# Rotary key columns of the paged rows in a tile of their own, two pages turned by one transpose, low part of the rotary queries on both partition halves

### What does this kernel compute?

```python
def one_seq(args):
    pt, qs, cn, krn = args
    c_all = jnp.concatenate([cache_c[m, pt].reshape(n_past, KV_RANK), cn], axis=0)
    kr_all = jnp.concatenate([cache_kr[m, pt].reshape(n_past, ROPE_DIM), krn], axis=0)
    k = mla_keys(c_all, kr_all, w_uk, g_kn)     # latent @ w_uk, the rotary part appended, normed per head
    s = jnp.einsum('qhd,thd->hqt', qs, k) * ATTN_SCALE
    p = jax.nn.softmax(jnp.where(mask[None], s, -jnp.inf), axis=-1)
    o_lat = jnp.einsum('hqt,tr->qhr', p, c_all)
    return jnp.einsum('qhr,rhd->qhd', o_lat, w_uv)
```

### What was edited?

The 64 rotary columns leave the row tile: `ROWS` has 257 columns a page instead of 321, and `KRS`, a new tile, has 64 columns a page without gaps. Two pages of `KRS` lie side by side, so one transpose of 128 columns, made for the even page, puts the rotary part of the even page on partitions 0 to 63 and that of the odd page on 64 to 127. For the odd page no rotary transpose is made; its ScalarE copy reads the same block of the bank again. VectorE writes the low part of the page's own half over the other half of the `CTH` block, on either side according to the page's parity. Since the high part now stands in either half, both halves of the rotary queries' low part `QL` hold values: a subtraction of 64x512 takes the place of a memset of 64x512. The first wait of TensorE for `qz_split` is lowered to the latent part, and GpSimd waits for all three subtractions. The transfers of the first sequence's pages are ordered by when their memory comes free, now separately for the two tiles.

```diff
-    ROW = KV + 1 + ROPE
-    ROWS = m.at("ROWS0", A0 + 4032, [PAGES, ROW]), m.at("ROWS1", A0 + 13016, [PAGES, ROW])
+    ROW = KV + 1
+    KRS = m.at("KRS0", A0 + 4032, [PAGES, ROPE]), m.at("KRS1", A0 + 13016, [PAGES, ROPE])
+    ROWS = m.at("ROWS0", A0 + 5056, [PAGES, ROW]), m.at("ROWS1", A0 + 14040, [PAGES, ROW])
...
-    def rows_sp(sp, s, i=0, pages=range(PAGES)):
+    def rows_sp(sp, s, i=0, pages=range(PAGES), rope=range(PAGES)):
...
-            sp.dma_start(ROWS[u][:, p:p + 1, KV + 1:ROW], a["cache_kr"][bass.ds(page, 1), :, :].rearrange("o t r -> t o r")).then_inc(rows_in[u][p // 8], 16)
+            if p in pages:
+                sp.dma_start(ROWS[u][:, p:p + 1, 0:KV], a["cache_c"][bass.ds(page, 1), :, :].rearrange("o t r -> t o r")).then_inc(rows_in[u][p // 8], 16)
+            if p in rope:
+                sp.dma_start(KRS[u][:, p:p + 1, :], a["cache_kr"][bass.ds(page, 1), :, :].rearrange("o t r -> t o r")).then_inc(rows_in[u][p // 8], 16)
...
-            ready = [p for p in range(PAGES) if min(((p + 1) * ROW - 1) // T, H - 1) == h]
-            rows_sp(sp, 0, pages=ready)
+            freed = lambda start, n: [p for p in range(PAGES) if min((start + (p + 1) * n - 1) // T, H - 1) == h]
+            rows_sp(sp, 0, pages=freed(PAGES * ROPE, ROW), rope=freed(0, ROPE))
...
-            kr = ROWS[u][:, half * 8:half * 8 + 8, KV + 1:ROW]
+            kr = KRS[u][:, half * 8:half * 8 + 8, :]
...
         pool.wait_ge(uk_ok, 3)
-        pool.wait_ge(qz_split, 2)
+        pool.wait_ge(qz_split, 3)
...
-        for k, c in enumerate((0, P, ROW - P)):
-            mm = pe.transpose(bank(6)[:, k * P:(k + 1) * P], row[:, p, c:c + P], IDENT)
+        for k in range(KV_T):
+            mm = pe.transpose(bank(6)[:, k * P:(k + 1) * P], row[:, p, k * P:(k + 1) * P], IDENT)
+        if p % 2 == 0:
+            mm = pe.transpose(bank(6)[:, KV:KV + P], KRS[s % 2][:, p:p + 2, :].rearrange("p a r -> p (a r)"), IDENT)
         mm.then_inc(row_t, 1)
...
-        dve.tensor_tensor(CTH[u][0:ROPE, rope], bank(6, slice(ROPE, P))[:, rope], CTH[u][ROPE:P, rope].bitcast(F32), ALU.subtract).then_inc(row_lo, 1)
+        own = slice(u * ROPE, (u + 1) * ROPE)
+        other = slice(ROPE - u * ROPE, P - u * ROPE)
+        dve.tensor_tensor(CTH[u][other, rope], bank(6, own)[:, rope], CTH[u][own, rope].bitcast(F32), ALU.subtract).then_inc(row_lo, 1)
...
-        pe.wait_ge(qz_split, 2)
+        pe.wait_ge(qz_split, 1)
...
-        dve.memset(rope(QL)[0:64].bitcast(F32), 0.0).then_inc(qz_zero, 1)
         dve.wait_ge(qz_hi, 1)
         dve.tensor_tensor(QL[:, 0:KV_T].rearrange("p k s c -> p k (s c)"), QA[:].rearrange("p k s h q -> p k (s h q)"), QH[:, 0:KV_T].rearrange("p k s c -> p k (s c)").bitcast(F32), ALU.subtract).then_inc(qz_split, 1)
-        dve.wait_ge(qz_zero, 1)
+        dve.wait_ge(qz_hi, 2)
+        dve.tensor_tensor(rope(QL)[0:64], QRS[0:64].rearrange("p s h q -> p (s h q)"), rope(QH)[0:64].bitcast(F32), ALU.subtract).then_inc(qz_split, 1)
         dve.wait_ge(qz_hi, 3)
         dve.tensor_tensor(rope(QL)[64:128], QZT[64:128, :], rope(QH)[64:128].bitcast(F32), ALU.subtract).then_inc(qz_split, 1)
```

More of the change, by code:

```diff
@@ L1442, in program @@
     qz_hi = stage_sem("attention", "qz_hi")
-    qz_zero = stage_sem("attention", "qz_zero")
     qz_split = stage_sem("attention", "qz_split")
@@ L1488, in program @@
     QUERY_COL = (0, 1088)
-    def rows_sp(sp, s, i=0, pages=range(PAGES)):
+    def rows_sp(sp, s, i=0, pages=range(PAGES), rope=range(PAGES)):
         u = s % 2
-        for p in pages:
+        for p in range(PAGES):
+            if p not in pages and p not in rope:
+                continue
             e = s * PAGES + p
@@ L1496, in rows_sp @@
             page = sp.value_load(at, min_val=0, max_val=POOL - 1)
-            sp.dma_start(ROWS[u][:, p:p + 1, 0:KV], a["cache_c"][bass.ds(page, 1), :, :].rearrange("o t r -> t o r")).then_inc(rows_in[u][p // 8], 16)
-            sp.dma_start(ROWS[u][:, p:p + 1, KV + 1:ROW], a["cache_kr"][bass.ds(page, 1), :, :].rearrange("o t r -> t o r")).then_inc(rows_in[u][p // 8], 16)
+            if p in pages:
+                sp.dma_start(ROWS[u][:, p:p + 1, 0:KV], a["cache_c"][bass.ds(page, 1), :, :].rearrange("o t r -> t o r")).then_inc(rows_in[u][p // 8], 16)
+            if p in rope:
+                sp.dma_start(KRS[u][:, p:p + 1, :], a["cache_kr"][bass.ds(page, 1), :, :].rearrange("o t r -> t o r")).then_inc(rows_in[u][p // 8], 16)
     def first_rows_sp(sp):
```

### What does the profiler show before the change?

The page is one execution under the profiler, slowest core; times in us unless marked ns, Lnnn a source line. Parts: engine busy times, 40 slices in busy tenths (PEclk is TensorE's granted clock), DMA queues, the critical chain, the costliest instruction groups (busy, mean ns, idle before and its releaser), DMA issues.

```text
span 3095.8 us, 69590 instructions
## 1 busy us (share of the span) xinstructions
PE 2983.4 (96%) x29055; PEld 2869.3 (93%) x29055; DVE 2121.1 (69%) x2689; ACT 1356.8 (44%) x2418; POOL 716.2 (23%) x557
## 2 busy tenths in 40 slices
PE   8999999999999999999999999999899998999999
PEld 8999997589999989999999999999888887999999
DVE  6977866656666663878777887864446655578976
ACT  4433434455555543344343443434445544334432
POOL 1322210410000002113321232430145443212321
PEclk9999999999999999999999999999899999999999
DMA  3323222111111202222222323212000001223222
GB/s 117 98 93 96 82 66 72 37 36 35 36 48 50 69 15 69 82 87 94 92 82 78 96 84 99 96 55 99 19 10 13 16 18 41 82 69 96 89 89 85
DMA packets 78975, 208.24 MB, mean 67 GB/s; under 512 B 25505, under 2 KB 42274, under 8 KB 63714
## 3 DMA queue, kind: packets, MB, share of 16 engines
q1 hardware_dynamic: 78690, 204.16, 20.8%
HBM read 198.63 MB, written 5.49 MB: 66 GB/s over the span
## 4 chain that ended last, share of the span: by engine, by line
PE 86%; DVE 7%; ACT 4%; issue 2%; POOL 1%; DMA 0%; POOLq 0%; DVEq 0%; ACTq 0%; SPq 0%
PE PS L469 25%; PE PS L285 23%; PE PS L1589 11%; PE PS L2479 7%; PE PS L2187 5%; PE PS L642 5%; PE PS L1570 1%; PE PS L1616 1%; DVE WL L269 1%; PE PS L2167 1%; DVE DOWN L771 1%; PE PS L1213 1%; DVE WL L435 1%; PE PS L1214 1%; PE PS L1232 1%
## 5 line engine op out<-in xcount | busy, mean ns | idle before, releaser
L408 POOL TENSOR_TENSOR WLF<-RAW 128x512 f32<-128x512 f32 x72 | 94.1, 1307 | 980.1 <-PE PS L285 657.7
L264 ACT ACTIVATE WH<-RAW 128x1536 fp32r<-128x1536 f32 (+3 forms) x112 | 171.4, 1530 | 324.3 <-PE PS L285 196.7
L269 DVE TENSOR_TENSOR WL<-RAW,WH 128x1536 fp32r<-128x1536 f32 (+3 forms) x113 | 217.8, 1928 | 118.5 <-ACT WH L264 118.5
L1589 PE MATMUL PS<-UKMH,CTH 128*128 128x384 f32 (+1 forms) x768 | 269.1, 350 | 0.8 <-POOL RQL L1532 0.8
L469 PE MATMUL PS<-XH,WH 128*128 128x288 f32 x864 | 255.0, 295 | 8.3 <-DVE M L510 8.3
L469 PE MATMUL PS<-XH,WL 128*128 128x288 f32 x864 | 255.3, 296 | 0.0
L1663 DVE TENSOR_REDUCE SS<-SQ 128x4 f32<-128x512 f32 x256 | 173.5, 685 | 119.2 <-ACT SQ L1648 117.2
L469 PE MATMUL PS<-XL,WH 128*128 128x288 f32 x864 | 254.7, 295 | 0.0
L1589 PE MATMUL PS<-UKMH,CTL 128*128 128x384 f32 (+1 forms) x768 | 252.4, 329 | 0.0
L1648 ACT ACTIVATE SQ<-PS 128x384 f32<-128x384 f32 (+1 forms) x384 | 172.3, 455 | 131.8 <-PE PS L1589 131.8
L285 PE MATMUL PS<-HH,WH 128*128 128x288 f32 x1056 | 225.3, 295 | 1.1 <-DVE WL L269 1.1
(11 more groups left out here) (636 smaller groups left out, 9091.6 us busy)
## 6 DMA issues: line engine op xcount, KB each, us to landing
RAW<-in_w SPq DMA_DIRECT2D x113, 1024.0 KB, 4.9
RAW<-in_w SPq DMA_DIRECT2D x48, 768.0 KB, 4.9
ROWS<-in_cache_c SPq DMA_DIRECT2D x128, 128.0 KB, 2.0
RAW<-in_w SPq DMA_DIRECT2D x16, 512.0 KB, 4.4
ROWS<-in_cache_kr SPq DMA_DIRECT2D x128, 32.0 KB, 1.8
RAW<-in_w SPq DMA_DIRECT2D x8, 384.0 KB, 3.2
X<-in_x SPq DMA_DIRECT2D x4, 576.0 KB, 7.3
out_y<-X SPq DMA_DIRECT2D x8, 288.0 KB, 2.3
```

The lines of the kernel that those rows point to most:

```text
L264: act.activation(WH[n % 2][:, 0:cols], RAW[n % 2][:, 0:cols], ACT.Copy).then_inc(rounded, 1)
L269: dve.tensor_tensor(WL[n % 2][:, 0:cols], RAW[n % 2][:, 0:cols], WH[n % 2][:, 0:cols].bitcast(F32), ALU.subtract).then_inc(item_split, 1)
L1589: mm = pe.matmul(out[:, 0:c1 - c0], c[u][:, x], w, start=t == 0, stop=t == 5)
```

### How long did it take before?

| | before |
|---|---|
| median of three runs | 3096.01 us (3094.02 to 3097.51) |
| span of the profiled execution | 3095.8 us |
| TensorE busy | 2983.4 us, 96% |
| VectorE busy | 2121.1 us, 69% |
| ScalarE busy | 1356.8 us, 44% |
| GpSimd busy | 716.2 us, 23% |
| first and last transpose of a page | at 629.6 and 1131.6 us of the span |
| mean granted TensorE clock | 0.983 of full speed |

### What happened to the run time?

About level: a run takes 0.22% less time than it did.

The changed kernel takes 3089.95 us in the median against 3097.17 us for the kernel before on the same chips, a ratio of 0.9978 with a 95% interval from 0.997 to 0.9985. So it is faster by 0.22%, or 6.8 us by the ratio, and the interval reaches from 4.6 to 9.3 us; the two medians differ by 7.2 us. Two of its thirteen executions took 4133 and 9521 us, for a reason that no trace here shows, and are left out of the ratio.

A forecast was written before the change was run, and what follows sets the result against it. TensorE, busy nearly without a gap, was taken to set the time. Transposes' 6.4 us less a fifth left 5.1 us; 0.7 us at the start made 5.8, put at 6.2: 3089.8 us, range 3086.5 to 3094.0.

The forecast's parts named there:

- a sum of 5.8 us raised to 6.2 us: Whole kernel: 5.1 us from the pages plus 0.7 us at the stage's start, put at 6.2 us for possibly dearer transposes.
- 0.10 us for a transpose: TensorE, odd pages: three transposes take 0.30 us, so one is worth about 0.10 us and the 64 dropped 6.4 us.
- A fifth of the gain lost in the waits for VectorE: Pages where TensorE waits for VectorE: fewer transposes mostly lengthen the wait, so a fifth of 6.4 us is lost.
- The 5.1 us predicted for the pages: Pages: what is left of the 64 transposes' 6.4 us after a fifth is taken as lost in waits.
- nearer 11 us in 17: Waits for VectorE's subtraction ahead of the transposes: 21.6 us in 34 entries counts matmuls and weight loads, so about half.
- 0.7 us at the start of the stage: Start of the stage: the lowered wait takes the second query subtraction, 0.69 us, off TensorE's path, saving 0.7 us.
- "VectorE's work for a page stays as it was": Pages where TensorE waits: VectorE's work per page is unchanged, so a shorter run of transposes mostly makes the wait longer.
- The 0.4 us added to the sum: Transposes: 0.10 us is a lower reading, one could be nearer 0.14 us, so 5.8 us was put at 6.2 us.
- The way to the slower side: VectorE's rotary subtraction, 0.29 us, might take twice as long changing partitions: 12.4 us lost, near 3103 us; slower had chance 0.04.

### Why the time fell to where the prediction put it, and which of its terms was missing

**The measured outcome and its cause.** The changed kernel takes 3089.95 us against 3097.17 us, 0.9978 of it (0.997 to 0.9985), and in the traces the changed stage is 7.9 us shorter. The main cause is the 64 dropped transposes: left out of the kernel before with nothing else changed, they shorten the pages by 5.05 us (493.33 to 488.28 us from the third page to the last). The second cause is VectorE, 2.1 us, and the third the earlier start, 0.7 us. The three sum to 7.9 us. The prediction was 3089.8 us, from a sum of 5.8 us raised to 6.2 us. That its number is met to 0.15 us is in part luck: it took 6.2 us off a median of 3096.01 us, and the measured fall is 7.2 us from 3097.17 us. The sum lacked one term of 2.1 us, and 0.4 us added for another reason stood in for a part of it.

**0.10 us for a transpose: right.** The prediction priced each of the 64 dropped transposes at 0.10 us. It was read from the start of three transposes to the start of the matmul behind them, 0.30 us. With the third one gone an odd page is 0.10 to 0.12 us shorter on the 46 pages that can be compared and that no wait follows. With all transposes put back into the changed kernel these pages return to their length of before within 0.02 us. The 273 ns that the rows give as a transpose's duration would have promised 17.5 us.

**A fifth of the gain lost in the waits for VectorE: right in mechanism and size.** TensorE may turn the next page only when VectorE has read the bank, and the prediction held that a shorter run of transposes there only lengthens the wait. With only the transposes dropped, the wait ahead of page 4 of a sequence grew from 0.56 to 0.67 us and the two pages took 4.24 us as before; the same holds for page 6. Two of the eight odd pages in seven of eight sequences give nothing, 14 of 64. Page 1 of the first sequence gave nothing either: it took 6.17 us in the changed kernel with and without its third transpose. The fifth was taken by estimate and not counted off the pages. The 5.1 us predicted for the pages were 5.05. The prediction also read the waits for VectorE ahead of the transposes as nearer 11 us in 17; TensorE's matmul rows, one by one, have 17 of them with 9.1 us in all, of which 5.3 us lie ahead of pages 4 and 6. Its sum did not use that number.

**0.7 us at the start of the stage: right.** The lowered wait was to take one query subtraction off TensorE's path. TensorE's first matmul with the queries came 3.00 us behind the stage's first, not 3.73 us. With the lowered wait alone in the kernel before it was 3.01 us, and what follows kept its distance to it.

**"VectorE's work for a page stays as it was": wrong, and this is the missing term.** The prediction put nothing for VectorE in the sum. In the changed kernel the wait ahead of page 4 is 0.49 us, not the 0.67 us of the dropped transposes alone, and pages 3 to 4 take 4.06 us, not 4.24; pages 5 to 6 gain 0.11 to 0.14 us likewise. That is about 0.30 us in each of seven sequences, 2.1 us. VectorE's latent subtraction on an odd page starts 0.87 us after the start of the 0.95 us reciprocal ahead of it; before it was 0.985 us, and it stays so with the transposes dropped and nothing else changed. Two runs separate the parts of the change. With the new tile, the new queries and the new waits, but the rotary part always on the same partitions, the subtraction starts after 0.985 us and pages 3 to 4 take 4.24 us. With the old tile and the rotary part changing sides, they are 0.87 and 4.07 us. So neither the tile nor the dropped transposes do it, but that even pages now have their rotary part on partitions 0 to 63. VectorE's rotary subtraction there reads PSUM from partition 0 and no longer from 64, and the operation that gains is the latent subtraction of the odd page behind it.

What decides can be read off the starts in VectorE's timeline, to the nanosecond in the trace, to 0.01 us in its rows. The table gives, for pages 2 to 7 of the second sequence, the time from the end of the operation ahead to the start of the latent subtraction, which reads PSUM from partition 0, and the partition at which the last VectorE operation that read PSUM ahead of it began:

| page | last read of PSUM, before | gap, before | last read, changed | gap, changed |
|---|---|---|---|---|
| 2 | from 64 | +31 ns | from 64 | +31 ns |
| 3 | from 64 | +32 ns | from 0 | -84 ns |
| 4 | from 64 | +31 ns | from 64 | +31 ns |
| 5 | from 64 | +31 ns | from 0 | -83 ns |
| 6 | from 0 | -78 ns | from 0 | -79 ns |
| 7 | from 0 | -83 ns | from 0 | -83 ns |

Where the last reader began at the same partition, the latent subtraction starts some 80 ns before its predecessor ends; where it began at another, 31 ns behind that end. That is 0.115 us for one start. On page 3 the subtraction is itself 0.06 us shorter, in all seven sequences, which makes up the 0.18 us; on page 5 it is 0.01 us shorter. Why page 3 gains that much more is not shown. Pages 6 and 7 were early already in the kernel before, where a softmax step had read PSUM from partition 0 in between. Its rows ahead of page 6:

```profile
711.66 0.28 DVE L1700 TENSOR_REDUCE MXC<-PS 64x1 f32<-64x128 f32 x1
711.98 0.25 DVE L1702 TENSOR_SCALAR DG<-CONST,MXC 64x64 f32<-64x64 f32 x1
712.15 0.41 DVE L1655 TENSOR_TENSOR CTL<-PS,CTH 128x256 fp32r<-128x256 f32 x1
```

On pages 13 and 15 of every sequence the gap changes in the same way, from 31 to about -83 ns, but TensorE waits for VectorE on neither and nothing is gained. On pages 8 and 9 the subtraction waits 2 to 3 us for ScalarE's copy and the difference is lost.

The partition of the last read is not all that counts. In the changed kernel's even pages the rotary subtraction reads PSUM from partition 0 right behind the latent one, which did so too, but it writes from partition 64 on. It starts 31 ns behind the end on all 64 of them, as here on page 4:

```profile
702.16 0.43 DVE L1661 TENSOR_TENSOR CTL<-PS,CTH 128x256 fp32r<-128x256 f32 x1
702.62 0.28 DVE L1665 TENSOR_TENSOR CTH<-PS,CTH 64x128 fp32r<-64x128 f32 x1
```

The Trainium skill has this rule, as a model, in VectorE: DVE Perf Modes, section "Two Vector instructions with no wait between them": a Vector instruction is held until all earlier ones have finished when an input starts in another quadrant (32 partitions) than the last read of the same memory did, or its output in another than the last output there. By that rule, of the six pages in the table exactly 3 and 5 change from held to not held and the rotary subtraction is held by its output, and the traces agree on both; the 0.115 us is this case's measurement.

**The 0.4 us added to the sum: wrong reason.** It stood for a transpose of up to 0.14 us. Transposes stayed at 0.10 to 0.12 us; what was more came from VectorE.

**The way to the slower side: did not come.** The rotary subtraction was feared to take twice its 0.29 us from the low to the high partitions. It takes 0.283 us in that direction and 0.294 us in the other, and the change of sides had the opposite effect on the time.

### What carries over to other kernels?

Price a dropped matmul by the distance between starts, then look page by page for a wait behind it: here 14 odd pages of 64 lay ahead of a wait and paid nothing, 46 others paid 0.10 to 0.12 us each, and a fifth taken off for the waits gave 5.1 us where 5.05 came. When a change moves an operand to other partitions, ask what the engine's next operation does as well as the moved one: on VectorE the gap of 0.115 us lay between two operations that the diff did not touch. Differences of 0.1 to 0.2% in the time don't tell causes apart; distances between fixed instructions in two traces did, to 0.02 us.

### What did the runs show of the hardware that was not expected?

- VectorE started the latent subtraction, which reads PSUM and writes from partition 0 on, about 80 ns before the operation ahead ended if the last PSUM reader had begun at partition 0 too, and 31 ns after that end if it had begun at partition 64 (table above, the same in all sequences). The rotary subtraction, whose output begins at partition 64 or whose input does, started 31 ns after the end in every case.
- The executions' spread goes in large part with the clock. Among 21 executions of the kernel before, 3093.35 to 3100.55 us, the mean granted clock goes from 0.985 to 0.982, and a straight line through them has 1.9 us for each 0.001 and accounts for 0.6 of the variance. In the eight traces the lower of TensorE's two levels (1.2 GHz) shows in 18 to 23 short stretches, 92 to 112 us of the span together. Two kernels that differ by 2 us should be compared at the same mean clock or by the traces.
